# Three feed-forwards begin on x times modulation, before the norm's root is known

## The diff under test

Feed-forwards 2, 3 and 4 (stages 2, 3 and 5) multiply their first two w1 chunks with x times modulation, without the root; the root, which belongs to a token and so to a column of the product, is applied to the product by VectorE, and the shift's product comes from two extra columns (386 in place of 384, in rows of 400). The mean and the spread stand between the matmuls of the first chunk. From the third chunk on the normed x is used as before. The bias table of the even mixer is loaded and masked in stage 0, and VectorE adds it to the scores in place of the matmul (queries and probabilities are turned about by ScalarE's access pattern). Two pairs of modulation columns move from feed-forwards to the scan mixer. The diff, cut to its core:

```diff
+TX = T + 2
+XP = T + 16
...
-        xh = sb("xh", [P, KT, T], F32R)
+        xh = sb("xh", [P, KT, XP], F32R)
...
-        xl = sb("xl", [P, KT, T], F32R)
+        xl = sb("xl", [P, KT, XP], F32R)
...
-        n_pairs = [14, 14, 14, 14, 4, 4]
+        n_pairs = [14, 14, 13, 13, 6, 4]
+        RAW_ENTRY = {s: i for i, s in enumerate([s for s in range(1, n_stages) if STAGES[s][0] == "ffn"])}
...
+        w1_pairs = {s: min(n_pairs[s], FT // 2 - (s in RAW_ENTRY)) for s in ffn_no}
...
+        def backward(ap):
+            blocks = ap.rearrange("p (b q) -> p b q", q=P)
+            return bass.AP(tensor=blocks.tensor, offset=blocks.offset + P - 1,
+                           ap=[blocks.ap[0], blocks.ap[1], [-1, P]])
 
...
+            def load_bias(head):
+                for half in range(2):
+                    row = head * RPB_R + ROWS + half
+                    src = bass.AP(tensor=na_rpb.tensor, offset=row * RPB_C + WIN_C - 1 - (GRID_W - 1),
+                                  ap=[[1, GRID_W], [RPB_C, SLOTS], [1, GRID_W]])
+                    sp.dma_start(bias[half * GRID_W:(half + 1) * GRID_W, head, :, :], src).then_inc(s_rpb, 16)
...
-                    first = 1 if s == 0 else 0
+                    first = 1 + (HEADS + 2) // 2 if s == 0 else 0
+                    if s == 0:
+                        for cc in range(2, 2 * first):
+                            load_w1(n0 + cc, cc % 2, w1, cc * P)
+                            if 2 < cc < HEADS + 3:
+                                load_bias(cc - 3)
+                        load_tables()
...
+            load_pairs(0, 0, 7)
+            pool.wait_ge(s_rpb, 16 * 2 * HEADS)
+            window(0)
+            window(1)
+            load_pairs(0, 7, 2)
+            window(2)
+            window(3)
+            load_pairs(0, 9)
...
+            def raw_hi(m, k):
+                if k == 0:
+                    act.wait_ge(s_mod, m + 2)
+                    nc.scalar.activation(xh[:, :, T:TX], prm[:, prm_tile(m, 0):prm_tile(m, 0) + KT, :], ACT.Copy)
+                act.wait_ge(s_x, 8 * m + k + 1)
+                for cnd, a, b in GROUPS:
+                    last = nc.scalar.activation(xh[:, k, a:b], x[:, k, a:b], ACT.Copy, scale=mod_a[:, k, cnd:cnd + 1])
+                last.then_inc(s_mh, 1)
+            def raw_tiles(m, a, b):
+                for k in range(a, b):
+                    squares(m, k, k + 1)
+                    if m in RAW_ENTRY:
+                        raw_hi(m, k)
+            def shifted(m, k):
+                for cnd, a, b in GROUPS:
+                    last = nc.scalar.activation(xh[:, k, a:b], xf[:, k, a:b], ACT.Identity,
+                                                bias=prm[:, prm_tile(m, 0) + k, cnd:cnd + 1])
+                last.then_inc(s_xh, 1)
+            def raw_norm(m):
+                act.wait_ge(s_used, BASE[m])
+                n = BASE[m] + 1
+                split_hi(n, n // 2, n % 2, chunk_size(n))
+                squares(m, KT - 1, KT)
+                act.wait_ge(s_ms, m + 1)
+                nc.scalar.activation(rr[:, :], ps[6][:, 0:2 * TB], ACT.Sqrt, bias=lb[:, 5, 0:1]).then_inc(s_rs, 1)
+                raw_hi(m, KT - 1)
+                act.wait_ge(s_rb, m + 1)
+                nc.scalar.activation(rbs[:, :], rb[:, 0:T], ACT.Copy).then_inc(s_rbs, 1)
...
+                def entry():
+                    m, first = s, 2 * RAW_ENTRY[s]
+                    def raw_silu(slot):
+                        act.wait_ge(s_ar, first + slot + 1)
+                        for e in range(2):
+                            nc.scalar.activation(sab[:, slot, e, :], ps[2 * slot + e][:, T:TX], ACT.Copy).then_inc(s_sab, 1)
+                        act.wait_ge(s_sab, 2 * (first + slot) + 2)
+                        for cnd, a, b in GROUPS:
+                            last = nc.scalar.activation(silu_a[slot][:, a:b], silu_a[slot][:, a:b], ACT.Silu,
+                                                        bias=sab[:, slot, 0, cnd:cnd + 1])
+                        last.then_inc(s_sa, 1)
+                    def next_weights(slot):
+                        act.wait_ge(s_used, n0 + slot + 1)
+                        split_hi(n0 + slot + 2, n0 // 2 + 1, slot, KT * 256)
+                    def gated_hi(slot):
+                        act.wait_ge(s_gm, g0 + slot + 1)
+                        nc.scalar.activation(gg[:, slot, 0, :], g_raw[slot][:, :], ACT.Copy).then_inc(s_gh, 1)
+                    def normed_hi(k):
+                        act.wait_ge(s_xr, 8 * m + k + 1)
+                        if k < KT - 1:
+                            act.wait_ge(s_xrd, (KT - 1) * RAW_ENTRY[s] + k + 1)
+                        else:
+                            act.wait_ge(s_used, n0 + 2)
+                        shifted(m, k)
+                    next_weights(0)
+                    raw_silu(0)
+                    for k in range(3):
+                        normed_hi(k)
+                    gated_hi(0)
+                    for k in range(3, KT):
+                        normed_hi(k)
+                    next_weights(1)
+                    raw_silu(1)
+                    gated_hi(1)
+                if s in RAW_ENTRY:
+                    entry()
...
+            def raw_lo(m, k):
+                if k == 0:
+                    dve.wait_ge(s_mh, 8 * RAW_ENTRY[m] + 1)
+                    nc.vector.tensor_tensor(xl[:, :, T:TX], prm[:, prm_tile(m, 0):prm_tile(m, 0) + KT, :],
+                                            xh[:, :, T:TX].bitcast(F32), ALU.subtract)
+                dve.wait_ge(s_mh, 8 * RAW_ENTRY[m] + k + 1)
+                for cnd, a, b in GROUPS:
+                    last = nc.vector.scalar_tensor_tensor(xl[:, k, a:b], x[:, k, a:b], mod_a[:, k, cnd:cnd + 1],
+                                                          xh[:, k, a:b].bitcast(F32), ALU.mult, ALU.subtract)
+                last.then_inc(s_ml, 1)
...
+            def raw_norm(m):
+                n = BASE[m] + 1
+                split_lo(n, n % 2, chunk_size(n))
+                dve.wait_ge(s_rs, m + 1)
+                nc.vector.reciprocal(rr[:, :], rr[:, :]).then_inc(s_ri, 1)
+                raw_lo(m, KT - 1)
+                dve.wait_ge(s_rbs, RAW_ENTRY[m] + 1)
...
+                def entry():
+                    def raw_scale(slot):
+                        dve.wait_ge(s_used, n0 + slot + 1)
+                        a, b = ps[2 * slot], ps[2 * slot + 1]
+                        nc.vector.tensor_tensor(silu_a[slot][:, :], a[:, 0:T], rbs[:, :], ALU.mult)
+                        nc.vector.tensor_tensor(g_raw[slot][:, :], b[:, 0:T], rbs[:, :], ALU.mult).then_inc(s_ar, 1)
+                    def raw_gate(slot):
+                        dve.wait_ge(s_sa, g0 + slot + 1)
+                        for cnd, a, b in GROUPS:
+                            last = nc.vector.scalar_tensor_tensor(g_raw[slot][:, a:b], g_raw[slot][:, a:b],
+                                                                  sab[:, slot, 1, cnd:cnd + 1], silu_a[slot][:, a:b],
+                                                                  ALU.add, ALU.mult)
+                        last.then_inc(s_gm, 1)
+                    def gated_lo(slot):
+                        dve.wait_ge(s_gh, g0 + slot + 1)
+                        nc.vector.tensor_tensor(gg[:, slot, 1, :], g_raw[slot][:, :], gg[:, slot, 0, :].bitcast(F32),
+                                                ALU.subtract).then_inc(s_gl, 1)
+                    for k in range(3):
+                        scaled(s, k, rbs)
+                    raw_scale(0)
+                    scaled(s, 3, rbs)
+                    scaled(s, 4, rbs)
+                    split_lo(n0 + 2, 0, KT * 256)
+                    raw_gate(0)
+                    low(s, 0)
+                    scaled(s, 5, rbs)
+                    low(s, 1)
+                    low(s, 2)
+                    scaled(s, 6, rbs)
+                    low(s, 3)
+                    gated_lo(0)
+                    scaled(s, 7, rbs)
+                    for k in range(4, KT):
+                        low(s, k)
+                    raw_scale(1)
+                    split_lo(n0 + 3, 1, KT * 256)
+                    raw_gate(1)
+                    gated_lo(1)
+                if late:
+                    entry()
                 for slot in range(2):
...
+                        if units[t][2]:
+                            pair, h2, what = units[t]
+                            if t == 2:
+                                dve.wait_ge(s_bias, 4)
+                            tab = bias[:, 2 * pair + h2, 4 - 2 * what:8 - 2 * what, :].rearrange("p r c -> p (r c)")
+                            link(nc.vector.tensor_tensor(scored[:, 0:NS_], scored[:, 0:NS_], tab, ALU.add))
                         link(nc.vector.reduce_max(smax[:, t:t + 1], scored[:, 0:width], AX))
                         nc.vector.tensor_scalar(smax[:, t:t + 1], smax[:, t:t + 1], -1.0, None, ALU.mult).then_inc(s_mx, 1)
...
```

(126 more changed lines are left out.)

118 lines of the change are left out of this document (60 added, 58 removed).

## What the kernel has to compute

```python
def modulated_norm(x, g, mod, j):
    return rms_norm(x, g) * (1 + scale) + shift      # shift, scale: rows 3j, 3j+1 of mod

def half_ffn(x, mod, j, g, w1, w2):
    a, b = jnp.split(modulated_norm(x, g, mod, j) @ w1, 2, axis=-1)
    return x + 0.5 * gate_of(mod, j) * ((jax.nn.silu(a) * b) @ w2)

for l in range(2):
    mp, ms = ada_params(c_ctx, ...), ada_params(c, ...)   # silu(cond) @ ada_w[l] + ada_b[l]
    x = half_ffn(x, m, 0, ...)
    x = x + gate_of(m, 1) * (even_mixer if l == 0 else hgrn2_bidir)(modulated_norm(x, ..., 1))
    x = half_ffn(x, m, 2, ...)
# even_mixer: heads of 64; prompt attends to itself, each sample row to a window of 16
# columns with the bias table rpb, and to 128 cached keys; one part goes through a 2D FFT
```

## The kernel as it stood

| | |
|---|---|
| time, median of 3 runs | 1670.21 us (1668.83 to 1673.65) |
| the profiled execution: its time / its span | 1663.64 us / 1662.0 us |
| PE (matmul) / PEld (weight load) busy | 1608.9 us (97%) / 1557.3 us (94%) |
| DVE (VectorE) / ACT (ScalarE) / POOL (GpSimd) busy | 1110.8 / 678.6 / 144.9 us |
| mean granted TensorE clock | 0.987 |

### One profiled run, no edit

The page is one execution under the profiler, slowest core; times in us unless marked ns, Lnnn a source line. Parts: engine busy times, 40 slices in busy tenths (PEclk is TensorE's granted clock), DMA queues, the critical chain, the costliest instruction groups (busy, mean ns, idle before and its releaser), DMA issues.

```text
span 1662.0 us, 29412 instructions
## 1 busy us (share of the span) xinstructions
PE 1608.9 (97%) x11138; PEld 1557.3 (94%) x11138; DVE 1110.8 (67%) x1942; ACT 678.6 (41%) x913; POOL 144.9 (9%) x196
## 2 busy tenths in 40 slices
PE   5999999989999999999999999999999989999998
PEld 3999999978889999999999999989999889999997
DVE  4788876654546888866788886566677768743333
ACT  3444422434325434322544432266666534444223
POOL 0000000031010100000000000003122000000000
PEclk8999999999999999999999999999999999999999
DMA  9666656675334666556466655554232334544342
GB/s 315 177 189 177 189 161 169 197 202 191 126 101 139 194 188 182 173 159 171 126 196 182 188 166 173 170 172 156 92 114 84 109 102 139 164 127 126 105 124 88
DMA packets 349452, 261.88 MB, mean 158 GB/s; under 512 B 15305, under 2 KB 326978, under 8 KB 349378
## 3 DMA queue, kind: packets, MB, share of 16 engines
q1 hardware_dynamic: 326178, 191.09, 39.8%
q0 software_dynamic: 18432, 67.12, 12.7%
q10 hardware_dynamic: 4768, 2.62, 0.5%
HBM read 257.65 MB, written 3.15 MB: 157 GB/s over the span
## 4 chain that ended last, share of the span: by engine, by line
PE 88%; DVE 5%; ACT 2%; SPq 2%; issue 1%; DMA 1%; POOL 1%; DVEq 0%; POOLq 0%; ACTq 0%
PE bank L1547 25%; PE bank L1549 25%; PE bank L1548 24%; PE bank L1701 2%; PE bank L1565 1%; DVE w_lo L993 1%; PE bank L1577 1%; PE bank L1715 1%; PE bank L1716 1%; PE bank L1706 1%; SPq L508 1%; PE bank L1688 1%; POOL bias L593 1%; ACT w_hi L636 1%; DMA first_ada<-in_ada_w 1%
## 5 line engine op out<-in xcount | busy, mean ns | idle before, releaser
L993 DVE TENSOR_TENSOR w_lo<-w_raw,w_hi 128x2048 fp32r<-128x2048 f32 (+1 forms) x188 | 391.3, 2081 | 317.5 <-ACT w_hi L636 316.1
L1547 PE MATMUL bank<-xh,w_hi 128*128 128x384 f32 x1568 | 533.4, 340 | 4.6 <-DVE w_lo L993 3.4
L1549 PE MATMUL bank<-xh,w_lo 128*128 128x384 f32 x1568 | 524.6, 335 | 0.0
L1548 PE MATMUL bank<-xl,w_hi 128*128 128x384 f32 x1568 | 524.3, 334 | 0.0
L636 ACT ACTIVATE w_hi<-w_raw 128x2048 fp32r<-128x2048 f32 (+1 forms) x188 | 325.5, 1731 | 271.4 <-PE bank L1549 262.9
L1547 PEld LDWEIGHTS bank<-xh,w_hi 128*128 128x128 f32 x1568 | 294.4, 188 | 9.7 <-issue 7.1
L1548 PEld LDWEIGHTS bank<-xl,w_hi 128*128 128x128 f32 x1568 | 294.6, 188 | 0.4
L1549 PEld LDWEIGHTS bank<-xh,w_lo 128*128 128x128 f32 x1568 | 294.3, 188 | 0.0
L1016 DVE SCALAR_TENSOR_TENSOR acc<-ada,cond,acc 128x256 f32<-128x256 f32 x644 | 283.3, 481 | 9.8
L1547 PE MATMUL bank<-gg,w_hi 128*128 128x384 f32 x768 | 261.3, 340 | 0.0
L1549 PE MATMUL bank<-gg,w_lo 128*128 128x384 f32 x768 | 258.5, 337 | 0.0
(11 more groups left out here) (203 smaller groups left out, 1622.1 us busy)
## 6 DMA issues: line engine op xcount, KB each, us to landing
w_raw<-in_ffn_w SPq DMA_DIRECT2D x176, 512.0 KB, 5.0
ada<-in_ada_w POOLq DMA_DIRECT2D x128, 512.0 KB, 4.0
w_raw<-in_mix_w_in SPq DMA_DIRECT2D x56, 512.0 KB, 4.6
w_raw<-in_ffn_w SPq DMA_DIRECT2D x64, 384.0 KB, 3.7
w_raw<-in_ffn_w SPq DMA_DIRECT2D x64, 320.0 KB, 4.1
first_ada<-in_ada_w SPq DMA_DIRECT2D x8, 1024.0 KB, 12.7
w_raw<-in_mix_w_out SPq DMA_DIRECT2D x16, 512.0 KB, 4.6
bias<-in_na_rpb SPq DMA_DIRECT2D x16, 96.0 KB, 7.2
```

The lines of the kernel that those rows point to most:

```text
L993: nc.vector.tensor_tensor(w_lo[slot][:, 0:size], w_raw[slot][:, 0:size], w_hi[slot][:, 0:size].bitcast(F32), ALU.subtract).then_inc(s_lo, 1)
L1547: nc.tensor.matmul(out, ah, bh, start=first, stop=False)
L1548: nc.tensor.matmul(out, ah, bl, start=False, stop=False)
L1549: return nc.tensor.matmul(out, al, bh, start=False, stop=last)
```

## Forecast, written ahead of the run

TensorE bounds the kernel, busy 1608.9 of 1662.0 us. Gross gain some 18 us, less 6 us of entry waits, about 1 for the scan mixer and 1 for softmax units: net 10 us, so 1660 us, range 1651 to 1668.

## On the chip

New time over old: 0.9884, so faster.

The kernel takes 1647.74 us after the change (median of 4 runs, 1645.96 to 1654.30), against 1669.52 us before (median of 4 runs). The ratio is 0.9884, with a 95% interval of 0.9859 to 0.9909: faster by 1.2%. The forecast said faster, 1660 us, but the time lies 3.3 us under the range. In later runs, with 20 of the kernel before, its median was 1667.22 us (1663.46 to 1673.80), so the gain is 19.5 to 21.8 us by medians. Between the two profiled executions it is 16.2 us in span (1662.0 to 1645.8).

What follows compares the result with a forecast made beforehand.

Steps and rivals of the forecast that it cites:

- the time lost at the entries: At three feed-forward entries: about 4.4 us of waits before first products and 4 before the mean go; 10 us with ragged start.
- the new waits for VectorE: At the three changed entries: TensorE waits some 2 us each for VectorE, 6 in all, mostly before the fourth chunk.
- a ragged start of the first products: At the feed-forward entries: uneven start of the first products, counted with the norm waits to make 10 us.
- 32 pieces of scaling and low parts: VectorE work at an entry before the fourth chunk: 0.41 us each, 13.1 us, part of 22 us in 19.
- The even mixer's sum: Even mixer: table matmuls save 7 us, the masked-table wait 1.5; longer softmax units cost 1.
- The scan mixer's two more pairs: Scan mixer: two more pairs of modulation columns cost about 1 us.
- The way to the other side: Even-mixer units and crowded entries each add 4 to 5 us waits, stage 0 table loads delay weights: 1676 us; slower 0.07.

## Review

### Why the prediction was right in kind and wrong in size

The main cause of the gain is the three feed-forward entries: with the old entries (and the old distribution of the modulation pairs) put back into the changed kernel it takes 1659.24 us in place of 1647.74, 11.5 us more. The rest is the even mixer, 7.7 us shorter in the trace; with its part of the change alone the kernel is 8.0 us faster than before by medians. Against that the scan mixer grew by 3.1 us. The forecast had the direction and both places, but expected a net of 10 us; the stages show 18.2 us (16.2 between the whole profiled executions, mostly because loads at the start landed 1.8 us later). The step that failed is the size of two terms, the time lost at the entries (10 us forecast, 16.4 measured) and the new waits for VectorE (6 us forecast, 2.6 measured).

**The entries were sized by their listed waits: 10 us forecast (8.4 of waits, the rest for a ragged start of the first products), 16.4 us gained.** From the last product of the stage before to the third chunk the three entries took 24.4, 24.6 and 24.7 us, and take 19.1 us each now. The listed waits (0.69, 0.58 and 1.46 us at the first of them) are only half of that. One part that was left out is the clock: at each of the three entries the granted clock fell from 1.00 to 0.50 (2.4 to 1.2 GHz), from 514.4 to 521.2 us at the first, so that the spread took 1.65 us in place of 0.83 and the first twelve products 3.65 in place of 2.18. With idle matmuls in the waits of the old kernel, and its norm otherwise as it was, the clock held in the profiled execution and the three feed-forwards lost 4.3 us; the median time fell by 3.5 us (ratio 0.9978, interval 0.9964 to 0.9993). The profile before showed it, unread: the means of the first products, 383 ns where the others have 340, and a mean granted clock of 0.987. The Trainium skill ("TensorE: Matmul & The Clock Gate", section "Part 1: The HAM clock gate (the "warmup" mystery)") says that the clock has only these two levels and that activity of TensorE releases the lower one; this case's rows agree with 0.50 and 1.00. The remaining 4 us per entry (23.0 to 19.1) are mostly the norm's chain between the products: with the clock held it is still 5.43 us from the last product to the first (512.76 to 518.19 us), and now it is 0.17 us, and 1.75 us for the two parts of the mean and the spread where they stand between products.

**The crowding on VectorE was oversized: 6 us of new waits forecast, 2.6 us measured.** The forecast put 32 pieces of scaling and low parts at 0.41 us each. That is the duration of one. Eight of them in a row take 2.64 us on the chain, 0.33 us each, because the next starts before the last has ended; even the busy time of the group of low parts before the change (34.2 us for 96) says 0.36. The Trainium skill ("VectorE: DVE Perf Modes", section "Two Vector instructions with no wait between them") says that an instruction that is held starts only when every earlier one has finished; the trace shows these not held, with starts 0.33 us apart on average at a mean duration of 0.41. With the splits and the rest VectorE needed 18.7 us from the spread root to the gate of the second chunk (516.25 to 534.94 us), not 22. The time it had was mis-sized too, to the other side: the forecast counted 9.0 us for a chunk of 48 products, at 188 ns, the listed duration of a weight load. Products start 0.174 us apart, so a chunk takes 8.4 us, the fourth could have started 27.7 us after the last product of the stage before and not 29, and VectorE had 17.4 us, not 19. What is left is the wait of 1.3 us before the fourth chunk, at two entries and in the place that was forecast. At the entry behind a feed-forward the spread comes earlier (6.6 us after the first product, not 8.7) and there is no wait.

**The even mixer's sum was right by luck: 7.5 us forecast (7 for the matmuls, 1.5 for the masks, 1 back), 7.7 us measured.** The matmuls were sized well: in each of 16 units of the mixer's attention TensorE takes 0.87 us from the first score product to the second with the table's matmul and 0.43 us without, so the matmuls were 6.9 us. With the addition alone put back on TensorE the kernel took 1652.17 us, 4.4 us more than changed. In the trace the mixer then took 5.3 us more, of which 1.6 us are the clock that fell at its entry in that execution. So the net of the matmuls is 3.7 us and 3.2 us come back, not 1: each addition puts 0.43 us into the softmax's chain, and TensorE waits 3.7 us for probabilities, 1.4 before. What made up for it is a queue that the forecast missed: before, the table's loads stood ahead of a chunk of weights, whose split waited 6.74 us for it and TensorE 2.17 us. With the 1.5 us for the masks that makes 3.7 of the 4.0 us that stayed won with the matmuls back. The wait for weights was in the list of waits (4.0 us in three), and was not read.

**The scan mixer's two more pairs cost 3.1 us, not 1.** A pair takes 16 matmuls of rows and 4 to turn them back there. With the old distribution of the pairs, put back together with the old entries, the scan mixer took 274.5 us again.

**The way to the other side did not come.** Loads of the table in the first stage did not lengthen it: 283.7 us from its first product to its last, as before. The entries' new waits and the longer softmax chain are real, 2.6 and 3.2 us, and smaller than what was won.

**The scatter goes with the clock too; at which places is open.** Medians moved by 19.5 to 21.8 us, the profiled executions by 16.2. Over 20 runs the kernel before goes from 1663.46 us at a mean granted clock of 0.989 to 1673.80 at 0.980, and the changed one from 1645.96 at 0.994 to 1654.30 at 0.988. The profiled execution of the kernel before (0.987) is one of its faster ones. Timed runs leave no trace, so where they lose the clock is not known; in the one profile where it fell at the mixers' entries as well, that cost 1.6 and 1.4 us.

### What to carry to other kernels

Size a gap on TensorE by the stretch from full pace to full pace, not by the listed waits: here the waits were 2.7 of 5.3 us, and the clock alone 1.4. Independent work moved into the gap (here products that need no root yet) saved both; matmuls of no use saved the clock's part in the profiled execution. Price work that is issued in a row by the step from start to start, or by its group's busy time over its count, never by the mean duration of one: that was too long for VectorE's pieces (0.41 us listed, 0.33 taken) and for weight loads (0.188 listed, 0.174 taken).

### What the runs showed that was not expected

The clock fell although no wait of PE at these entries was longer than 1.46 us, and before the fall none was longer than 0.72 us: at the first of them, from 511.99 to 514.4 us TensorE did the two-column matmuls of the mean with short waits between them. At the mixers' entries sixteen matmuls of modulation rows (1.07 us) stand in the same stretch, and there the clock stayed at 1.00 in four profiles of five, not in the fifth; that these matmuls are the reason was not tested by themselves. With nine small ones in the waits it stayed at 1.00 at all three feed-forward entries of the profiled execution. That was the fastest of twelve (1660.20 us at a mean clock of 0.995); the others went down to 0.985, so they ran longer at the lower clock, where is not known.
